# A transformer layer with two kinds of attention and routed experts: TensorE's gate matmuls moved ahead of the values in a unit of attention

**Profiler page.** The page is one execution under the profiler, slowest core; times in us unless marked ns, Lnnn a source line. Parts: engine busy times, 40 slices in busy tenths (PEclk is TensorE's granted clock), DMA queues, the critical chain, the costliest instruction groups (busy, mean ns, idle before and its releaser), DMA issues.

```text
span 1982.5 us, 26984 instructions
## 1 busy us (share of the span) xinstructions
PE 1740.8 (88%) x8926; PEld 1414.3 (71%) x8926; DVE 1092.4 (55%) x1740; ACT 971.9 (49%) x1479; POOL 402.7 (20%) x348
## 2 busy tenths in 40 slices
PE   7779999989999899999997799549999999999970
PEld 1757686768778868787775699537888788788760
DVE  1433323242322443434245635559999999999956
ACT  3332323332332143434337703218888888898841
POOL 0062443044400000000000000211332333233215
PEclk9889999989797989999998999659999999999985
DMA  8032133225111321010004422229999999999946
GB/s 315 22 106 91 59 117 107 86 70 155 43 54 44 99 64 59 12 59 6 27 16 165 162 97 86 107 98 348 375 367 369 369 373 371 370 379 369 375 165 244
DMA packets 159159, 337.04 MB, mean 170 GB/s; under 512 B 19043, under 2 KB 83711, under 8 KB 158436
## 3 DMA queue, kind: packets, MB, share of 16 engines
q1 hardware_dynamic: 143496, 300.78, 42.3%
q0 software_dynamic: 15008, 34.94, 5.0%
q10 hardware_dynamic: 572, 0.19, 0.1%
HBM read 313.66 MB, written 38.96 MB: 178 GB/s over the span
## 4 chain that ended last, share of the span: by engine, by line
PE 64%; DVE 12%; DMA 8%; issue 8%; ACT 7%; SPq 1%; POOL 0%; POOLq 0%; DVEq 0%; ACTq 0%
PE bank L1273 20%; PE bank L647 10%; PE bank L582 10%; PE bank L668 6%; DMA e_raw<-in_w 5%; PE bank L847 5%; PE bank L881 5%; DVE e_lo L1261 3%; PE bank L863 2%; PE bank L832 2%; ACT e_hi L1255 2%; PE bank L2109 1%; SPq L1627 1%; DMA xt<-in_x 1%; DVE xT_lo L1333 1%
## 5 line engine op out<-in xcount | busy, mean ns | idle before, releaser
L1261 DVE TENSOR_TENSOR e_lo<-e_raw,e_hi 128x1024 fp32r<-128x1024 f32 x376 | 445.5, 1222 | 22.6 <-ACT e_hi L1255 20.3
L1255 ACT ACTIVATE e_hi<-e_raw 128x1024 fp32r<-128x1024 f32 x384 | 394.0, 1054 | 78.4 <-DMA e_raw<-in_w 58.3
L1273 PE MATMUL bank<-e_hi,xT_hi 128*128 128x512 f32 x512 | 207.8, 406 | 16.2 <-DVE xT_lo L1333 16.2
L1273 PE MATMUL bank<-e_hi,xT_lo 128*128 128x512 f32 x512 | 202.0, 395 | 0.0
L1273 PE MATMUL bank<-e_lo,xT_hi 128*128 128x512 f32 x512 | 201.1, 393 | 0.0
L1762 POOL TENSOR_TENSOR e_lo<-e_raw,e_hi 128x1024 fp32r<-128x1024 f32 x8 | 18.5, 2335 | 680.4 <-ACT e_hi L1255 680.4
L647 PE MATMUL bank<-h_hi,qk_hi 128*128 128x512 f32 x320 | 139.3, 435 | 5.0 <-DVE qk_lo L461 5.0
L1273 PEld LDWEIGHTS bank<-e_hi,xT_hi 128*128 128x128 f32 x512 | 97.2, 190 | 47.7 <-issue 22.0
L582 PE MATMUL bank<-h_hi,gw_hi 128*128 128x512 f32 x256 | 120.8, 472 | 9.8 <-ACT rs_head L600 5.0
L647 PE MATMUL bank<-h_hi,qk_lo 128*128 128x512 f32 x320 | 126.2, 394 | 0.0
L647 PE MATMUL bank<-h_lo,qk_hi 128*128 128x512 f32 x320 | 126.1, 394 | 0.0
(11 more groups left out here) (298 smaller groups left out, 4065.8 us busy)
## 6 DMA issues: line engine op xcount, KB each, us to landing
e_raw<-in_w SPq DMA_DIRECT2D x384, 512.0 KB, 5.6
bg_w<-in_w_ada POOLq DMA_DIRECT2D x16, 1024.0 KB, 5.5
qk_raw<-in_w_in SPq DMA_DIRECT2D x20, 512.0 KB, 8.0
ada_w<-in_w_ada SPq DMA_DIRECT2D x4, 2048.0 KB, 16.8
gw_raw<-in_w_in SPq DMA_DIRECT2D x32, 256.0 KB, 2.9
g_tmp<-d_gate SPq DMA_DIRECT2D x8, 1024.0 KB, 4.9
y_slot<-d_y SPq DMA_DIRECT2D x16, 512.0 KB, 10.3
xt<-in_x SPq DMA_DIRECT2D x4, 1024.0 KB, 18.7
```

The costliest lines, as they stand in the source:

```text
L1255: A.activation(e_hi[i][:, :, :], e_raw[place % 6][:, :, :], ACT.Copy).then_inc(e_hi_ok, 5 if first and i == 7 else 1)
L1261: V.tensor_tensor(e_lo[i][:, :, :], e_raw[place % 6][:, :, :], e_hi[i][:, :, :].bitcast(F32), ALU.subtract).then_inc(e_lo_ok, 1)
L1273: mm = nc.tensor.matmul(dst, lhs[a], rhs[b], start=first and n == 0, stop=last and n == 2)
```

**Timings so far.**

- time, median of 3 runs: 1992.75 us (1991.49 to 2001.79)
- profiled execution: 1984.31 us, span 1982.5 us
- PE (TensorE matmul) busy: 1740.8 us, 88%
- DVE (VectorE) busy: 1092.4 us, 55%
- ACT (ScalarE) busy: 971.9 us, 49%
- mean granted TensorE clock: 0.919 of full speed

**Computes.**

```python
def _forgetting_attention(q, k, v, log_f):
    ...
    for blk in range(S // Q_BLOCK):
        s0 = blk * Q_BLOCK
        s1 = s0 + Q_BLOCK
        logits = jnp.einsum('bqhe,bkhe->bhqk', q[:, s0:s1], k[:, :s1]).astype(jnp.float32) * scale
        logits = logits + cum[:, :, s0:s1, None] - cum[:, :, None, :s1]
        ...
        p = jax.nn.softmax(jnp.where(causal, logits, -jnp.inf), axis=-1)
        outs.append(jnp.einsum('bhqk,bkhe->bqhe', p.astype(v.dtype), v[:, :s1]))
    return jnp.concatenate(outs, axis=1)

def _mixer(h, rel_bias_table, w_in, b_forget, q_gain, k_gain, w_branch_a, w_branch_b, w_out):
    proj = h @ w_in
    ...
    ya = _forgetting_attention(qa, ka, va, log_f).reshape(B, S, FOX_WIDTH)
    ...
    for g, (window, dilation) in enumerate(DIL_GROUPS):
        ...
        o_g, lse_g = _dilated_group(qd[:, :, hs], kd[:, :, hs], vd[:, :, hs], rel_bias_table[:, hs], window, dilation)
    ...
    gate_a = jax.nn.sigmoid(proj[..., OFF_GATE_A:OFF_GATE_B])
    gate_b = jax.nn.sigmoid(proj[..., OFF_GATE_B:N_IN])
    merged = gate_a * (ya @ w_branch_a) + gate_b * (yd @ w_branch_b)
    return merged @ w_out
```

**Patch.** In each unit TensorE's order was: transposes of unit `u`, values of `u - 1`, scores of `u + 2`, gate matmuls. Now the gate matmuls follow the transposes, ahead of the values and scores. In units 6, 10 and 14 of the forgetting pairs the order stays as it was. The instructions of the other engines and their order are unchanged.

```diff
--- before.py
+++ after.py
@@ -916,13 +916,16 @@
             for u in range(16):
                 turn(u)
                 turned = g < 0 and u in (6, 10, 14)
+                if not turned:
+                    pe_gate(jp, u)
                 if turned:
                     turn_y((u - 6) // 4)
                 elif u:
                     values(u - 1)
                 if u + 2 < 16:
                     scores(u + 2)
-                pe_gate(jp, u)
+                if turned:
+                    pe_gate(jp, u)
                 if turned:
                     pe.wait_ge(yT_ok, 4 * (jp - 6) + (u - 6) // 4 + 1)
                     values(u - 1)
```

**Estimate beforehand.** TensorE was taken to bound the attention stage, so only its waits counted. 1992.75 us plus 20 for added gate waits minus 14 for removed values' waits gave about 1999 us, range 1986 to 2012.

**Effect.** The kernel now needs 1.7% more time.

The changed kernel takes 2025.99 us (median of 4 runs, 2014.12 to 2038.44) against 1992.12 us (4 runs, 1984.99 to 2001.79): a ratio of 1.0168, 95% interval 1.0086 to 1.0249, so it is slower by about 34 us. The profiled execution took 2032.22 us, 48 us more than the profiled one of before, so the profiles differ by more than the medians do; it is the second longest of the four.

What follows compares the result with a forecast made beforehand.

Steps and rivals of the forecast that it cites:

- The added wait: First gate matmul of a result, dilated units: waits for ScalarE's eviction of the last one, 18 boundaries, estimated 30 us.
- The step from 30 to +20: At the gate result boundaries: 30 us of estimated waits, less the 9.8 us that they cost before, gives +20 us.
- The waits that were to go: Values' waits for VectorE's copies and once ScalarE's copy of transposes: nearly all of 16.7 us can go, counted as 14.
- The transposes nearer to their scores: Transposes get one gate block less behind the scores; short chain to the exponentials, only 1.1 us waited before; no charge.
- a possible gain after pauses: In the strongest opposite case, 1981 us, the throttle could grant more clock after pauses; faster by over 0.5% had chance 0.17.

**Why the prediction was wrong: the right cost, a gain that did not come, and the clock.**

**The cause.** The kernel got slower because the first matmul of a gate result now stands right behind the transposes. All gate results (24 matmuls each) go through one PSUM bank, and ScalarE evicts a result one unit late, behind the exponential, the copy of the transposes and the splits of weights. The values and scores used to cover that; now TensorE waits for it, 36.2 us instead of 9.8, and more of its work runs at the lower clock. Three changes to the kernel show that the loss comes from here. With only the units that begin a result in the new order the kernel takes 2028.3 us, a ratio of 1.0169, all of the loss (1.0168). With all units but these in the new order it takes 1996.7 us, 1.0015. With TensorE's order left as changed and ScalarE evicting in the same unit it takes 1984.0 us, 0.9935, and the gate waits 6.3 us. How much of it acts through the waits and how much through the clock is less clear, as said below.

**The added wait: right.** The prediction counted 18 units of the dilated pairs in which TensorE must wait for an eviction, and 30 us of waits there; they measured 31.6 us. One by one they differ: 8 estimated at 1.5 us and 6 at 2.2 us came out as eight of 2.1 to 4.6 us, most of them with a split ahead of the eviction, and six of 1.0 to 1.6 us, and 4 estimated at 1.3 us as 0.85 us each. The longest, 4.59 us at 161.9 us, was that long since GpSimd held VectorE and with it ScalarE's exponential; with short GpSimd operations it was 2.12 us. The step from 30 to +20 was short: it took off all 9.8 us of before, but 3.2 of these lay in the forgetting pairs and did not go (4.6 us after). All gate waits together rose by 26.4 us.

**The waits that were to go, -14 us: this step failed.** It said that the values, moved behind the gate matmuls, would find VectorE's copy of the previous result ready. These waits, with the one for the transposes' copy, were 16.7 us before and 16.4 us after, while that for the copy in the tail units of the forgetting pairs (units 6, 10 and 14, which transpose finished results) rose from 4.2 to 6.9 us. Two things were overlooked.
- The long ones come from VectorE being held up, not from a queue a gate block long. Its split of 0.69 us took 2.95 us in the kernel before and 3.15 us in the changed one, while a GpSimd operation of 3.6 us ran. The cover is short too: the prediction put it at 2 to 7 gate matmuls, and it is 2 to 12 in the units of the dilated pairs that have any, and 1 to 5 in the forgetting ones. More matmuls ahead of the values only move such a wait: the one of 2.39 us at 161.7 us before turned up inside the 4.59 us pause of the gate. With the two large GpSimd operations cut to 8 of 256 columns, the values' waits for VectorE in the dilated pairs fell from 11.3 to 3.9 us in the old order, and from 8.4 to 4.4 us in the new.
- In the last unit of a pair the gate matmuls used to stand between the values of units 14 and 15, and covered VectorE's copy of the first. Now the two sets of values stand together: a wait of 0.41 us in each of the six dilated pairs and of 0.47 us in each of the four forgetting ones, 4.3 us in all. The longer wait in the tail units fits the order of the work too, though no run isolates it: the scores of unit 15 have no gate matmuls behind them any more in unit 13, so less time passes before ScalarE, still at their exponential, has to copy out the transposed result.

**The clock: left out of the sum.** The attention stage (dilated and forgetting pairs) in the profiled execution of each kernel, against the kernel before:

| | TensorE not busy, us | TensorE busy, us | granted clock, dilated / forgetting | time, ratio |
|---|---|---|---|---|
| kernel before | 50.6 | 801.9 | 0.90 / 0.98 | 1 |
| changed kernel | +28.4 | +27.7 | 0.87 / 0.93 | 1.0168 |
| new order only where a result begins | +7.4 | +33.7 | 0.84 / 0.97 | 1.0169 |
| new order except there | +19.4 | +1.3 | 0.93 / 0.91 | 1.0015 |
| new order, eviction in the same unit | +10.5 | -15.5 | 0.93 / 0.97 | 0.9935 |

The matmuls are the same in all five, so the busy time differs mainly by the clock. The time not busy alone does not rank these kernels: the one with 7.4 us more of it is as slow as the one with 28.4, and the one with 19.4 is as fast as before. The clock counts as much as the pauses do, with either sign. It is not chance alone: all four runs with only the result-starting units moved have a mean clock of 0.903 to 0.907, below all 19 of the kernel before (0.908 to 0.925). Each row is one execution, though, and why moving the starts lowers the clock stays open. The prediction took the clock only as a possible gain after pauses; such a gain did show in the dilated pairs of the last two kernels, with more time not busy and a clock of 0.93.

The Trainium skill, "TensorE: Matmul & The Clock Gate", Part 1, says that the array runs at half its clock until matmul activity releases it, and falls back when idle. The fall agrees: the gate matmul at 641.25 us, behind a pause of 2.44 us, took 0.63 us and the last one ahead of the pause, at 636.23 us, 0.40 us. For the return the trace differs: the matmuls ran on without a gap from 644 to 656 us, and yet the clock stayed at 1.2 GHz until 663 us.

**The transposes nearer to their scores: rightly not charged.** Their wait for the exponentials is 1.1 us before and after.

**The total.** +20 - 14 = +6 us was forecast. Measured is a loss of 34 us by the medians. In the profiles the gate's waits are 26 us more and the values' 2 us more, where 20 more and 14 less had been counted, and the busy time at the lower clock adds 28 us in the attention stage; behind it 8.6 us came back, and this execution was 48 us longer than the profiled one of before.

**What to carry to other kernels.**

When work is moved ahead in one engine's queue, look at what its first instruction waits for, and at where that stands in the other engine's queue; moving the other end with it (the eviction one unit earlier) turned 1.0168 into 0.9935. Before a wait is booked as a gain, find out why its releaser is late: a few hundred ns of ordinary lag are covered by moved work, an operation held up for 3 us by another engine is not. Where TensorE bounds a stage, read busy time and granted clock beside the idle time, since the same matmuls took 477 to 528 us in the dilated pairs of these kernels, and the waits alone would have ranked them wrongly.

**What the hardware showed.**

- A subtraction on VectorE with two inputs in SBUF, 128x512, took 0.69 us alone and 2.95 to 3.15 us when it began about 1 us into a GpSimd operation of 3.60 us; it ended some 0.55 us behind it. With that operation made small it was 0.69 us again. This agrees with the Trainium skill, "SBUF — State Buffer", Who interferes with whom: a VectorE instruction with two SBUF inputs contends with a GpSimd instruction that reads SBUF, over ports that are an exclusive lock.
- TensorE's clock fell to 1.2 GHz in or behind short pauses, and then stayed there for 17 to 27 us though the matmuls had resumed. In the changed kernel it fell near 448 and 639 us, in pauses of 2.67 and 2.44 us for the eviction, near 356 us behind waits of 1.37 and 0.88 us for VectorE (the eviction's pause of 2.42 us came only after that), and near 554 us in a wait of 2.22 us for VectorE. The kernel before shows two such stretches of 24 us too, from 516 and 595 us, behind pairs of waits of 1.01 and 0.38 us. Other waits of the same size have 3 to 7 us of low clock behind them or none. What ends these stretches, and why the order with gate matmuls ahead of the values has a granted clock of 0.93 in the dilated pairs where its starts do not wait, is open.
- Runs of one kernel differ mostly by the clock: those of before go from 1978.67 us at 0.925 to 2003.99 us at 0.908.
